# One program without stage barriers, with K/V/Q/O projections inside the attention loop, for a two-layer hybrid trunk

### What does this kernel compute?

```python
D_MODEL, SEQ, N_HEADS, HEAD_DIM, D_FF = 1024, 4096, 16, 64, 2816
def modulate(x, shift, scale): return x * (1.0 + scale[:, None, :]) + shift[:, None, :]
def short_conv_mixer(h, w_in, conv_w, w_out):
    gb, gc, v = jnp.split(h @ w_in, 3, axis=-1)
    return (gb * causal_depthwise_conv3(gc * v, conv_w)) @ w_out
def shared_kv(x, c, ...):
    h = modulate(x, kv_shift, kv_scale)              # both from silu(c) @ w_ada_kv + b_ada_kv
    k, v = heads(h @ w_k), heads(h @ w_v)
    return k, v, cumsum(log_sigmoid(h @ w_f + b_f))  # F
def forgetting_attention(h, w_q, k, v, F, w_o):
    p = softmax(causal(q[t] . k[s] / 8 + F[t] - F[s]))
    return (p @ v) @ w_o
def swiglu(h, w_gate, w_up, w_down): return (silu(h @ w_gate) * (h @ w_up)) @ w_down
for l in range(2):
    sh1, sc1, g1, sh2, sc2, g2 = split(silu(c) @ w_ada[l] + b_ada[l], 6)
    y = short_conv_mixer(modulate(x, sh1, sc1), ...) if l == 0 else forgetting_attention(modulate(x, sh1, sc1), ...)
    x = layer_norm(DEEPNORM_ALPHA * x + g1 * y, ln1_g[l], ln1_b[l])
    x = layer_norm(DEEPNORM_ALPHA * x + g2 * swiglu(modulate(x, sh2, sc2), ...), ln2_g[l], ln2_b[l])
```

### Which lines change?

The whole program is rewritten around fixed SBUF addresses ("homes"). All barriers are gone; each buffer has its own semaphores, and the layer norm of a stage's last tile is woven into the next stage. The weights are laid out on the host in the order of use and are cast to bf16 by the DMA that loads them, issued by GpSimd. The modulation vectors are products with a row of silu(c) and row sums on VectorE; 16 of the 112 come ahead of the convolution, 96 between its matmuls. Input and output are kept feature-major (the host transposes), so TensorE's transposes of both are gone. The convolution runs the input projection of tile t+1 ahead of the output projection of tile t. The residual is divided by alpha (EPS and the gate vectors with it), which saves a scaling. The layer norms of the feed-forward stages and of attention sum the 8 feature chunks on VectorE (feed-forward: squares on ScalarE) and use one matmul with ones in place of 8. K/V, Q and output projections all run between the attention matmuls. One attention unit is now one block of 128 keys for two heads; the value product has the probabilities as its weights and 65 columns of V (64 and a one) as moving columns, and its result, with queries on the partitions, is normalized and turned back by a matmul with the identity.

The diff is cut to its core.

```diff
--- before.py
+++ after.py
@@ modulation
-                for b2 in range(2):
-                    ins = pe.matmul(banks[(g % 2) * 4 + half * 2 + b2][0:1, :], cact[:, kc:kc + 1],
-                                    stg[i % 6][:, b2 * 512:(b2 + 1) * 512], start=(kc == 0), stop=(kc == KC - 1))
...
+    def dve_ada(k):
+        j = ada_order[k]
+        dve.wait_ge(ada_in[k % 7], 16 * (k // 7 + 1))
+        dve.scalar_tensor_tensor(out=ADA[k % 7][:, :], in0=ADA[k % 7][:, :], scalar=1.0, in1=CROW[:, :],
+                                 op0=ALU.mult, op1=ALU.mult, accum_out=modA[:, j:j + 1]).then_inc(ada_s, 1)
@@ weights
-            dve.wait_ge(w_in[i % 6], 16 * (i // 6 + 1))
-            dve.tensor_copy(out=dst, in_=stg[i % 6][:, 0:n]).then_inc(cast[0], 1)
...
-        barrier()
+    Wg = at("Wg", 0, [128, NFC, KC * 128], BF16)
+    Wu = at("Wu", 45056, [128, NFC, KC * 128], BF16)
+    Wd = at("Wd", 90112, [128, 8, NFC * 128], BF16)
...
+    def pool_wgroup(l, W_, src_, sems, i):
+        lo, hi = FG[i]
+        pool.dma_start(out=W_[:, lo:hi, :], in_=src_[l, lo:hi].rearrange("f p c -> p f c")).then_inc(sems[i], 16)
...
+    def pool_weights_0():
+        pool.wait_ge(ada_s, ADA_ALL)
+        pool.wait_ge(ch_s, 8 * NT)
+        for i in (0, 1, 3, 4, 5):
+            pool_wgroup(0, Wg, w_gate, wg_in, i)
+        pool.wait_ge(ci_s, 24 * NT)
+        pool_wgroup(0, Wu, w_up, wu_in, 0)
+        pool_wgroup(0, Wu, w_up, wu_in, 1)
+        pool.wait_ge(c_yc, 8 * (NT - 1))
+        pool_wgroup(0, Wg, w_gate, wg_in, 2)
+        for i in range(2, 6):
+            pool_wgroup(0, Wu, w_up, wu_in, i)
+        pool.wait_ge(c_aout[0], 16 * (NT // 2))
+        for m in range(3):
+            pool_wd(0, m)
...
+    def pool_weights_1a():
...
+        for i in range(6):
+            pool_wgroup(1, Wg, w_gate, wg_in, i)
+            if i < 4:
+                pool_wgroup(1, Wu, w_up, wu_in, i)
+
+    def pool_weights_1b():
+        pool.wait_ge(m_s, NUN)
+        pool_wgroup(1, Wu, w_up, wu_in, 4)
+        pool.wait_ge(m_ob, 8 * NT)
+        pool_wgroup(1, Wu, w_up, wu_in, 5)
+        pool.wait_ge(f_yc, N_YC + 8 * NT)
+        for m in range(8):
+            pool_wd(1, m)
@@ convolution, the order of TensorE's work
+    add_in(0)
+    for t in range(NT):
+        if t + 1 < NT:
+            add_in(t + 1)
+        s_out[t] = len(conv_uses)
+        conv_uses.extend(("o", t, m, 0) for m in range(8))
@@ feed-forward, layer norm
-            for m in range(KC):
-                ins = pe.matmul(banks[0][:, :], onesb[:, :], h[:, m, :], start=(m == 0), stop=(m == KC - 1))
-            ins.then_inc(mean_s, 1)
+        pe.matmul(banks[0][:, :], onesb[:, :], SUMb[:, :], start=True, stop=True).then_inc(f_mean, 1)
@@ attention
+        for p in range(8):
+            first[8 * c + p] = len(units)
+            units += [("off", c, p, j) for j in range(4 * c)]
+            units += [("dA", c, p, 0), ("dC", c, p, 0), ("dB", c, p, 0)]
...
+    def pe_score(i):
...
+        if i >= 2:
+            pe.wait_ge(m_exp, i - 1)
+        sb = pair[i % 2]
+        kb, qb = k_home(g), Q6[g % 3]
+        if kind == "off":
+            for a in range(2):
+                ins = pe.matmul(sb[:, a * TT:(a + 1) * TT], kb[:, a, j * 128:(j + 1) * 128], qb[:, a, :],
+                                start=True, stop=True)
...
+    def pe_value(i):
...
+            for a in range(2):
+                if a == 1 and i == first[g] and g > 0:
+                    pe.wait_ge(m_fin, 2 * g)
+                for s_ in range(4):
+                    ins = pe.matmul(O[a][:, s_, :], pt[:, a * TT + s_ * 128:a * TT + (s_ + 1) * 128],
+                                    vb[:, j, a, 0:65], start=(j == 0 and s_ == 0), stop=False, skip_group_check=True)
...
+    def pe_turn(g):
+        c, p = g // 8, g % 8
+        pe.wait_ge(m_ob, g + 1)
+        pe_wait_side(("t", c, p))
+        for s_ in range(4):
+            ins = pe.matmul(sbank(("t", c, p))[:, s_ * 128:(s_ + 1) * 128], OB[g % 2][:, s_, :], identb[:, :],
+                            start=True, stop=True)
+        ins.then_inc(m_t, 1)
...
+    def side_groups(c):
+
+        new, old = c + 1 < NT, c > 0
+        out_ = []
+        if new and c > 0:
+            out_ += [("f", c + 1, 0)] + [("k", c + 1, n) for n in range(8)]
+        if new:
+            out_ += [("v", c + 1, n) for n in range(8)]
+        if old:
+            out_ += [("y", c - 1, n) for n in range(8)]
...
+    pre = [("f", 0, 0)] + [(k, 0, n) for k in "kvq" for n in range(8)] + [("f", 1, 0)] + [("k", 1, n) for n in range(8)]
...
+    def pe_mix(back):
...
+        for i in range(NUN):
+            now[0] = i
+            pe_score(i)
+            if i >= 2:
+                pe_value(i - 2)
+            if turned < 8 * NT and begin["t", turned // 8, turned % 8] == i:
+                pe_turn(turned)
+                turned += 1
+            next(side, None)
+
+    def act_exp(i):
+        kind = units[i][0]
+        act.wait_ge(m_s, i + 1)
+        if i >= 3:
+            act.wait_ge(m_pv, i - 2)
+        w = 512 if kind == "dC" else 1024
+        act.activation(out=PT[i % 3][:, 0:w], in_=pair[i % 2][:, 0:w], func=AF.Exp).then_inc(m_exp, 1)
```

More of the change, by code:

```diff
@@ L20 @@
 ALPHA = float((2.0 * 2) ** 0.25)
-EPS = 1e-5
+EPS = 1e-5 / (ALPHA * ALPHA)
 NEG = -30000.0
[L23 to L32, removed]
+SBUF0 = 16512
+CONST = 207872
 def build():
@@ new lines, in build, with until, chain @@
+    now = [0]
+    def until(p):
+        while now[0] < p:
+            yield
+    def chain(*gens):
+        for g_ in gens:
+            yield from g_
+    c_in = sem("c_in")
+    cst_in = sem("cst_in")
+    f_h = [sem("f_h%d" % i) for i in range(2)]
+    cb_in = sem("cb_in")
+    crow_in = sem("crow_in")
+    crow_s = sem("crow_s")
+    ada_in = [sem("ada_in%d" % i) for i in range(7)]
+    ada_s = sem("ada_s")
+    mod_s = sem("mod_s")
+    pv_s = sem("pv_s")
+    cst_s = sem("cst_s")
+    win_in = [sem("win_in%d" % i) for i in range(8)]
@@ new lines, in build @@
+    wout_in = [sem("wout_in%d" % i) for i in range(2)]
+    x_in = [sem("x_in%d" % i) for i in range(2)]
+    xs_in = [sem("xs_in%d" % i) for i in range(4)]
+    ch_s = sem("ch_s")
+    ci_s = sem("ci_s")
+    v_cp = sem("v_cp")
+    u_done = sem("u_done")
+    cin_s = sem("cin_s")
+    cout_s = sem("cout_s")
+    tap = sem("tap")
+    cv_s = sem("cv_s")
+    z_done = sem("z_done")
+    c_yc = sem("c_yc")
+    c_y = sem("c_y")
+    c_rb = sem("c_rb")
+    c_mean = sem("c_mean")
+    c_cen = sem("c_cen")
@@ new lines, in act_chs, with act_crb @@
+    def act_chs():
+        for t in range(1, NT):
+            for k in range(8):
+                yield from until(HSLOT[t, k])
+                act_h(t, k)
+    def act_crb(t, m):
+        rb = Hc[1] if t == NT - 1 else RB
+        act.wait_ge(c_y, 8 * t + m + 1)
+        if m == 0 and t == NT - 1:
+            act.wait_ge(ci_s, 24 * NT)
+        elif m == 0 and t > 0:
+            act.wait_ge(c_var, t)
+        act.activation(out=rb[:, m, :], in_=Xc[t % 2][:, m, :], func=AF.Copy).then_inc(c_rb, 1)
@@ new lines, in build @@
+    FG = [(0, 3), (3, 7), (7, 11), (11, 15), (15, 19), (19, 22)]
+    FG_AT = {lo: i for i, (lo, hi) in enumerate(FG)}
+    wg_in = [sem("wg_in%d" % i) for i in range(6)]
+    wu_in = [sem("wu_in%d" % i) for i in range(6)]
+    wd_in = [sem("wd_in%d" % i) for i in range(8)]
+    f_g = sem("f_gate")
+    N_G = NFC * NT
+    f_u = sem("f_up")
+    N_U = NFC * NT
+    f_sl = sem("f_silu")
+    N_SL = NFC * NT
+    f_gm = sem("f_gm")
+    N_GM = NFC * NT
+    f_yc = sem("f_yc")
+    N_YC = 8 * NT
+    f_y = sem("f_y")
@@ new lines, in build @@
+    N_Y = 8 * NT
+    f_sum = sem("f_sum")
+    N_SUM = 14 * NT
+    f_sb = sem("f_sb")
+    N_SB = 2 * NT
+    f_mean = sem("f_mean")
+    N_MEAN = NT
+    f_cen = sem("f_cen")
+    N_CEN = 8 * NT
+    f_sq = sem("f_sq")
+    N_SQ = 8 * NT
+    f_var = sem("f_var")
+    N_VAR = NT
+    f_lnr = sem("f_lnr")
+    N_LNR = 2 * NT
+    f_nrm = sem("f_nrm")
+    N_NRM = 8 * NT
+    f_lnx = sem("f_lnx")
+    N_LNX = 8 * NT
+    f_lnh = sem("f0_lnh")
+    f_lnh1 = sem("f1_lnh")
+    f_hkout = sem("f0_hkout")
@@ new lines, in build @@
+    m_onesout = sem("m_onesout")
+    m_kq = [sem("m_kq%d" % i) for i in range(6)]
+    m_vin = [sem("m_vin%d" % i) for i in range(6)]
+    m_ald = sem("m_ald")
+    m_s = sem("m_s")
+    m_exp = sem("m_exp")
+    m_pv = sem("m_pv")
+    m_fin = sem("m_fin")
+    m_rc = sem("m_rc")
+    m_ob = sem("m_ob")
+    m_t = sem("m_t")
+    m_ot = sem("m_ot")
+    m_f = sem("m_f")
+    m_lf = sem("m_lf")
+    m_nf = sem("m_nf")
+    m_init = sem("m_init")
+    m_fb = sem("m_fb")
+    m_fbout = sem("m_fbout")
@@ new lines, in build @@
+    m_k = sem("m_k")
+    m_v = sem("m_v")
+    m_q = sem("m_q")
+    kev = {"act": sem("m_kev_act"), "dve": sem("m_kev_dve")}
+    vev = {"act": sem("m_vev_act"), "dve": sem("m_vev_dve")}
+    qev = {"act": sem("m_qev_act"), "dve": sem("m_qev_dve")}
```

(189 more changed lines are left out.)

2571 lines of the change are left out of this document (1245 added, 1326 removed).

### What does the profiler show before the change?

One profiled execution on the slowest core, in us unless ns is written; L12 is line 12 of the kernel. 1 busy time (PEld: TensorE's weight loads), 2 busy tenths in 40 slices (PEclk: granted clock), 3 DMA queues, 4 the chain that ended last, 5 costly groups with the idle time before them and its releaser, 6 DMA issues.

```text
span 5083.6 us, 56840 instructions; the slowest of 8 cores (5051.9 to 5083.6 us)
## 1 busy us (share of the span) xinstructions
PE 4245.5 (84%) x19200; PEld 1810.7 (36%) x19200; DVE 1915.9 (38%) x2661; ACT 2026.6 (40%) x2593; POOL 194.4 (4%) x327
## 2 busy tenths in 40 slices
PE   8657777659999999398888888888887389999996
PEld 1123333224444444143333333333232134444443
DVE  0135555523322222343446645433424323333332
ACT  0023333432222222332767777777777122222222
POOL 1100000010000000011000000000000000000000
PEclk9878989879999999699999999999999699999998
DMA  9841120181111110585234334332422541111111
GB/s 274 230 143 58 46 79 25 50 286 46 46 62 59 42 42 34 179 254 161 81 120 130 121 88 125 88 120 79 128 78 76 180 166 42 42 42 42 42 42 50
DMA packets 187880, 508.34 MB, mean 100 GB/s; under 512 B 92882, under 2 KB 104594, under 8 KB 171154
## 3 DMA queue, kind: packets, MB, share of 16 engines
q1 hardware_dynamic: 152180, 310.04, 19.9%
q0 software_dynamic: 35424, 194.66, 10.8%
HBM read 386.63 MB, written 118.02 MB: 99 GB/s over the span
## 4 chain that ended last, share of the span: by engine, by line
PE 66%; ACT 13%; DMA 8%; DVE 7%; issue 5%; POOL 0%; ACTq 0%; DVEq 0%; POOLq 0%; SPq 0%; PEldq 0%
PE pair L658 12%; PE pair L645 11%; PE pair L640 11%; ACT PT L1340 10%; PE pair L1302 7%; PE pair L1288 6%; PE pair L175 4%; PE pair L335 3%; PE pair L345 3%; PE pair L952 2%; PE pair L960 2%; DMA f_AX<-w_up 2%; DMA f_AX<-w_gate 1%; PE pair L1258 1%; PE pair L1245 1%
## 5 line engine op out<-in xcount | busy, mean ns | idle before, releaser
L1340 ACT ACTIVATE PT<-pair 128x1024 bf16<-128x1024 f32 (+1 forms) x1152 | 1067.0, 951 | 437.6 <-PE pair L1288 184.5
L1302 PE MATMUL pair<-PT,VB 128*128 128x512 bf16 (+3 forms) x2304 | 649.0, 363 | 224.7 <-ACT PT L1340 214.3
L640 PE MATMUL pair<-f_H,f_Wg 128*128 128x512 bf16 x2816 | 670.4, 381 | 131.4 <-ACT f_Wg L586 67.9
L645 PE MATMUL pair<-f_H,f_Wu 128*128 128x512 bf16 x2816 | 673.1, 382 | 31.9 <-DVE f_G L761 31.9
L1288 PE MATMUL pair<-QT,KB 68*128 68x512 bf16 (+3 forms) x2304 | 666.7, 365 | 9.7 <-DMA HQ<-hqd 9.4
L658 PE MATMUL pair<-f_G,f_Wd 128*128 128x512 bf16 x2816 | 610.4, 379 | 9.5 <-DVE f_G L761 9.5
L761 DVE TENSOR_TENSOR f_G<-pair,f_SL 128x512 bf16<-128x512 f32 x352 | 243.1, 691 | 685.2 <-PE pair L645 559.2
L1391 DVE RECIPROCAL RL<-pair 64x512 f32<-64x512 f32 x88 | 295.6, 3359 | 441.3 <-PE pair L1302 440.9
L640 PEld LDWEIGHTS pair<-f_H,f_Wg 128*128 128x128 bf16 x2816 | 276.9, 98 | 466.3 <-issue 141.4
L708 ACT ACTIVATE f_SL<-pair 128x512 f32<-128x512 f32 x352 | 207.3, 589 | 516.8 <-PE pair L640 504.7
L335 PE MATMUL pair<-H,Win 128*128 128x512 bf16 x1536 | 353.7, 392 | 67.1 <-ACT H L378 46.3
(11 more groups left out here) (156 smaller groups left out, 3266.9 us busy)
## 6 DMA issues: line engine op xcount, KB each, us to landing
f_AX<-axs SPq DMA_DIRECT2D x16, 2048.0 KB, 8.5
mstg<-w_ada POOLq DMA_DIRECT2D x48, 512.0 KB, 7.1
mstg<-w_ada SPq DMA_DIRECT2D x48, 512.0 KB, 7.2
XT<-x SPq DMA_DIRECT2D x8, 2048.0 KB, 8.0
axs<-AX POOLq DMA_DIRECT2D x8, 2048.0 KB, 7.3
hs<-H POOLq DMA_DIRECT2D x16, 1024.0 KB, 10.0
f_H<-hs SPq DMA_DIRECT2D x16, 1024.0 KB, 10.8
axs<-f_AX POOLq DMA_DIRECT2D x8, 2048.0 KB, 6.6
```

Source lines behind the costliest of these rows:

```text
L640: ins = pe.matmul(rbank(("g", t, f))[:, :], Wg[:, kc, f * 128:(f + 1) * 128], h[:, kc, :], start=(kc == 0), stop=(kc == KC - 1))
L645: ins = pe.matmul(rbank(("u", t, f))[:, :], Wu[:, kc, f * 128:(f + 1) * 128], h[:, kc, :], start=(kc == 0), stop=(kc == KC - 1))
L1302: ins = pe.matmul(banks[4 + g % 2][:, q0:TT], VB[g % 3][:, j, :], PT[i % 3][:, col:col + TT - q0], start=(j == 0), stop=(j == 4 * c + 2))
L1340: act.activation(out=PT[i % 3][:, 0:width(c, k)], in_=pairs[i % 2][:, 0:width(c, k)], func=AF.Exp).then_inc(exp_s, 1)
```

### How long did it take before?

| what | us |
|---|---|
| time, median of 2 runs (5251.15 to 5541.01) | 5396.08 |
| profiled execution, its own time | 5085.24 |
| span of its slowest core (granted clock of TensorE 0.943) | 5083.6 |
| TensorE busy | 4245.5 (84%) |
| ScalarE busy | 2026.6 (40%) |
| VectorE busy | 1915.9 (38%) |
| modulation and loading of the convolution's weights | 0 to 290 |
| convolution | 290 to 1019 |
| feed-forward 0 (one tile: 118.6 us) | 1019 to 2064 |
| load for K/V, then K/V projections | 2064 to 2362 |
| attention, with its edges | 2362 to 4006 |
| feed-forward 1 (one tile: 120.9 us) | 4006 to 5083.6 |

### What was expected?

The bound was taken to differ by stage: DMA in modulation, ScalarE's exponentials in attention. Savings of 1075 us from the profiled 5085 gave 4010, plus 90 for late loads and coupling: 4100 us, 3930 to 4380 in 8 of 10 cases.

### Faster or slower?

The changed kernel takes 4158.37 us (median of 11 runs, 4143.31 to 4665.66) against 5186.13 us before (10 runs, 5070.51 to 5583.83). The kernel before was timed beside each group of experiments, and its fastest time lay between 5070.5 and 5077.4 us.

What follows compares the result with a forecast made beforehand.

Steps and rivals of the forecast that it cites:

- The terms for the start, the convolution and attention: Savings forecast before the first projection, in the convolution and in attention: minus 240, minus 220 and minus 400 us.
- those for the two feed-forward stages: Savings forecast for feed-forward 0 and feed-forward 1: minus 85 and minus 130 us.
- the 90 us put on top for late loads and tighter coupling: Whole kernel: 90 us added to the summed 4010 us for casting loads that arrive late and for tighter coupling.
- K/V move under the exponentials: Attention: K/V stage (237 us) and its load (61 us) go under the exponentials; 1540 instead of 1942 us, minus 400.
- ScalarE's pace of 1.26 us: Attention before: ScalarE paces, 635 exponentials of 1024 columns filling 800 us, 1.26 us each.
- the 8448 narrow matmuls take about 500 us: Attention's value product: 8448 matmuls of 65 columns, each with its weight load, take about 500 us, no more than 512-column ones.
- only 16 of 112 modulation rows are needed, 33 us: Before the first projection: 16 rows, 8.4 MB, load in 33 us, so 290 us shrink to about 50, minus 240.
- the convolution comes near TensorE's pace, 64 us a tile: Convolution: reordered, without transposes, 96 modulation products on VectorE; 64 us a tile, 510 instead of 729 us, minus 220.
- feed-forward 0 loses its exposed loads, and feed-forward 1 too: Feed-forward 0 loses exposed weight loads and 14 statistics matmuls a tile, minus 85; feed-forward 1 finds weights loaded, minus 130.
- The way to the other side: Attention: narrow matmuls take 219 ns each without overlap, value product 1850 us, attention 2750, kernel 5400; slower by over 2%: 0.02.

### Why was the prediction right, and where a step missed?

Forecast were 4100 us, 3930 to 4380; measured were 4158 us. The direction and the size of the whole held. The terms for the start, the convolution and attention were too large by 44, 27 and 123 us, those for the two feed-forward stages too small by 31 and 10. That leaves 153 us; the 90 us put on top for late loads and tighter coupling covered most of it. That this came out close was in part luck, as the price of the hidden K/V work was not among its reasons.

What caused the outcome: it has no single cause, and the largest that was shown by itself, the order of TensorE's work in attention, is one the prediction never named. Before, TensorE took the value product of the newest exponential, waited for it, and only then computed scores for the next one, so that ScalarE and TensorE took turns. Putting that product two units back in the kernel before, and nothing else, took 235 us off (5074.6 to 4839.8), and TensorE's waits for exponentials in its value product went from 214 us to 4; putting it one unit back in the changed kernel added 209. With that order the K/V and attention stages of the kernel before came to 1697 us, where the changed kernel takes 1665. Each of these, undone alone in the changed kernel, cost time as well: the value product with 65 moving columns in place of 512, 104 us; weight loads ahead of their stage, 94; K/V projections inside attention, 89; the convolution's new order, 72. These overlap and need not add up to the 927 us between the fastest runs. The rest was not taken apart on the chip: the modulation no longer holds up everything (290 us to 94 before dense work), and a feed-forward tile takes 114.4 us in place of 118.6 and 120.9, with one matmul in place of eight for each of the two statistics and no output transposes.

- That K/V move under the exponentials, 1088 units at 1.3 us and 120 us around them, for minus 400: the term that was mis-sized. It measured 277 us. The loop took 1545 us from the first exponential to the last, 1.42 us a unit. The prediction took ScalarE's pace of 1.26 us as given, though ScalarE stood idle for 195 of the 800 us it was read from, and the K/V work as free beneath it. In fact that pace came from the order of TensorE's work and fell to 1.0 us in dense stretches, while the K/V work was not free: with it put ahead of the loop the loop shortened by 179 us, near all of its estimated 190 us of matmuls, and the kernel took 89 us more, most of it idle time in and around the stage of its own.
- Against 1.3 us a unit the time was lost early. The first five chunks (of 512 queries each), with few units beside as much projection work as the later ones, took 741 us for 440 units (1.68 each, forecast 572), and TensorE was busy for 632 of the 741 us. The last three took 803 us for 648 units (1.24 each, forecast 842).
- A wait that the fixed homes made was not in the forecast either. The slots for K and V grow from chunk to chunk, and at chunks 5, 6 and 7 the first slot overlaps the one the last head pair still reads; its loads start after that pair, and the chain of waits has 20 to 26 us for each. (By the address formula the slots overlap at chunks 1 and 2 too; there the chain has 6 us at chunk 1 and nothing at chunk 2.) With slots that avoid the overlap the kernel took 4061.5 us, 82 less. Doing the next chunk's projections earlier made it 62 us longer, and 60 us longer with the new slots, so late stores were not the cause.
- That the 8448 narrow matmuls take about 500 us, no more than the wide ones did: wrong on the safe side. Eight give way after 0.25 us, about 260 us in all by that spacing. The 0.06 us used for the forecast was that of a mask matmul with 128 columns, not 65. The comparison did not follow from its own numbers: at 0.216 us for 512 columns the wide ones come to about 456 us, an estimate by columns. With the wide form put back the kernel took 104 us more.
- That only 16 of 112 modulation rows are needed, 33 us: the rows were counted, not the bytes that share the queues with them. In the first 94 us the DMA engines were 97% busy at 244 GB/s, some 23 MB: the convolution's weights, the input and further modulation rows as well. One load of modulation rows was 46.6 us under way; VectorE waited 20.6 us for such rows in all.
- That the convolution comes near TensorE's pace, 64 us a tile: it took 536 us, 67 a tile, with TensorE busy for 467. The order mattered: with the old one TensorE waited 93.3 us for the gated products, with the new one 40.1.
- That feed-forward 0 loses its exposed loads, and feed-forward 1 too: right, and by more than forecast. Besides their shorter tiles the two stages became 82 and 88 us shorter (116 less 8 x 4.2, 140 less 8 x 6.5). Holding the loads back in the changed kernel exposed only 34 and 24 us of loads of the up weights in the chain of waits, so most of these 82 and 88 us is likely the staging and casting on the engines, which held-back casting loads do not bring back; this last is argued from the two profiles, not isolated.
- The way to the other side, 219 ns for each narrow matmul and 5400 us in all, did not come about. 219 ns is the recorded length of a mask matmul with 128 columns, that of a narrow one is 201 ns on average, and matmuls overlap. Its sum was off as well: 2750 in place of 1540 us for attention makes 4100 into 5310 us.

### What carries over to other kernels?

When two engines wait for each other in a loop, look at which consumer stands between the producer's result and the next input it needs: moving that consumer one more unit back costs a line, and a buffer where none is spare (both kernels had three for the probabilities already), and was worth more here than hiding a whole stage. Work hidden under another engine's time is only free as far as that loop has slack; price it by what the loop becomes, stretch by stretch where the amount of other work per step changes. When buffers are given fixed addresses with sizes that change, check for each phase change that the first new buffer lies clear of the last old one.

### What did the runs show of the hardware?

With narrow value matmuls the granted clock was lower than with wide ones. In chunk 6 of the changed kernel, as the side matmuls ran out, TensorE had short waits of 0.5 to 0.8 us between scores and narrow value products. From 2870.6 us its matmuls ran at half the rate for some 3 us, and after a further wait of 1.38 us again, until 2901 us:

```profile
2867.92 0.59 PE L1124 MATMUL pair<-Q,KA 68*128 68x512 bf16 x2 [0.52 <-ACT PT L1284]
...
2868.83 0.59 PE L1124 MATMUL pair<-Q,KA 68*128 68x512 bf16 x2
2870.22 0.61 PE L1148 MATMUL pair<-VA,PT 128*128 128x65 bf16 x8 [0.80 <-DVE TS L1438]
2870.64 1.04 PE L1124 MATMUL pair<-Q,KA 68*128 68x512 bf16 x2
...
2876.94 0.70 PE L1124 MATMUL pair<-Q,KA 68*128 68x512 bf16 x2 [1.38 <-ACT PT L1284]
...
2877.89 1.04 PE L1124 MATMUL pair<-Q,KA 68*128 68x512 bf16 x2
```

```profile
2885.00:2890.00 5.00, 5.00 (x41) 2.88 (x40) 4.67 (x10) 3.92 (x5) 0.00 (x0) 0.50 0.00 0
```

The second fence is a stretch of the busy times: a granted clock of 0.50, that is 1.2 GHz, with TensorE busy throughout. The pair of score matmuls takes 1.04 us in place of 0.59, a unit 1.29 us in place of 1.0, and the clock stayed down although the engine now had no idle time by the record. With the wide value product the same chunk was granted 1.00, with as much idle time of TensorE (8.6 us, against 8.7 with the narrow one, both without the first stop); what it is about the narrow form that lowers the clock is not shown. So a form that saves TensorE time can hand part of it back through the clock: here it kept a gain of 104 us in all.
